# Asking for the expert weights from two engines' queues instead of one

**Profiler page.** The page is one execution under the profiler, slowest core; times in us unless marked ns, Lnnn a source line. Parts: engine busy times, 40 slices in busy tenths (PEclk is TensorE's granted clock), DMA queues, the critical chain, the costliest instruction groups (busy, mean ns, idle before and its releaser), DMA issues.

```text
span 2583.8 us, 25098 instructions
## 1 busy us (share of the span) xinstructions
PE 2246.1 (87%) x9986; PEld 1441.3 (56%) x9986; DVE 848.5 (33%) x1453; ACT 570.4 (22%) x825; POOL 300.7 (12%) x520
## 2 busy tenths in 40 slices
PE   7999899999899998989999996987778778777784
PEld 6646667787777877777887773332223222222221
DVE  3356666223655235656343233100000010000002
ACT  4101343323222232334332220110001000000002
POOL 0031000001332004430000000111111111111110
PEclk9999999999999999999999997999999999999998
DMA  4222212232222222124544568999999999999998
GB/s 177 65 73 82 74 66 82 82 98 90 77 79 89 94 95 82 61 83 160 186 163 130 183 223 353 416 412 414 415 414 415 414 414 415 415 413 415 410 412 317
DMA packets 139469, 584.94 MB, mean 226 GB/s; under 512 B 20224, under 2 KB 22400, under 8 KB 85984
## 3 DMA queue, kind: packets, MB, share of 16 engines
q1 hardware_dynamic: 117008, 526.56, 52.2%
q10 hardware_dynamic: 12288, 37.17, 3.8%
q0 software_dynamic: 10064, 19.66, 2.8%
HBM read 560.78 MB, written 39.85 MB: 232 GB/s over the span
## 4 chain that ended last, share of the span: by engine, by line
PE 54%; DMA 31%; DVE 7%; ACT 3%; issue 2%; POOL 1%; SPq 1%; ACTq 0%; DVEq 0%; POOLq 0%
PE bank L614 30%; DMA mem<-w_up 15%; DMA streamed<-w_up 13%; PE bank L635 10%; PE bank L835 6%; PE bank L743 2%; DMA mem<-x_rows,mem 2%; ACT parts L958 1%; DVE parts L1270 1%; SPq L415 1%; PE bank L790 1%; PE bank L794 1%; PE bank L729 1%; DVE mem L1452 1%; DVE mem L1373 0%
## 5 line engine op out<-in xcount | busy, mean ns | idle before, releaser
L614 PE MATMUL bank<-parts 128*128 128x512 f32 x3648 | 869.9, 398 | 19.1 <-ACT mem L1092 6.3
L614 PEld LDWEIGHTS bank<-parts 128*128 128x128 f32 x3648 | 694.4, 192 | 172.9 <-issue 10.1
L835 PE MATMUL bank<-mem 128*64 128x512 f32 (+1 forms) x892 | 415.3, 615 | 102.7 <-DMA mem<-w_up 69.0
L1270 DVE TENSOR_TENSOR parts<-mem,parts 128x1024 fp32r<-128x1024 f32 (+1 forms) x208 | 261.6, 1259 | 667.2 <-ACT parts L958 665.2
L836 PE MATMUL bank<-mem 128*64 128x512 f32 (+1 forms) x884 | 413.3, 617 | 0.0
L958 ACT ACTIVATE parts<-mem 128x1024 fp32r<-128x1024 f32 (+1 forms) x208 | 218.1, 1050 | 796.8 <-PE bank L614 485.3
L835 PE MATMUL bank<-streamed,mem 128*64 128x512 f32 x676 | 319.1, 619 | 81.1 <-DMA streamed<-w_up 60.5
L836 PE MATMUL bank<-streamed,mem 128*64 128x512 f32 x684 | 323.8, 621 | 0.0
L835 PEld LDWEIGHTS bank<-mem 128*64 128x64 f32 x892 | 121.4, 143 | 362.6 <-issue 343.0
L635 PE MATMUL bank<-parts 128*128 128x512 f32 x1152 | 265.4, 392 | 3.1 <-DVE parts L1270 3.1
L835 PEld LDWEIGHTS bank<-streamed,mem 128*64 128x64 f32 x676 | 90.9, 142 | 283.6 <-issue 275.0
(11 more groups left out here) (243 smaller groups left out, 1824.5 us busy)
## 6 DMA issues: line engine op xcount, KB each, us to landing
mem<-w_down SPq DMA_DIRECT2D x75, 1024.0 KB, 29.1
mem<-w_gate SPq DMA_DIRECT2D x70, 1024.0 KB, 28.0
mem<-w_up SPq DMA_DIRECT2D x69, 1024.0 KB, 28.3
mem<-w_in SPq DMA_DIRECT2D x136, 512.0 KB, 3.3
streamed<-w_up SPq DMA_DIRECT2D x59, 1024.0 KB, 28.8
streamed<-w_gate SPq DMA_DIRECT2D x58, 1024.0 KB, 28.5
streamed<-w_down SPq DMA_DIRECT2D x53, 1024.0 KB, 28.9
mem<-w_o SPq DMA_DIRECT2D x32, 512.0 KB, 3.7
```

The costliest lines, as they stand in the source:

```text
L614: last = nc.tensor.matmul(banks[bank + f][:, :], lhsT=ww[:, kk, f * P:(f + 1) * P], rhs=xx[:, k, :], start=k == 0 and i == 0, stop=k == CK ...
L835: nc.tensor.matmul(bank[0:R, :], lhsT=weights[0], rhs=first, start=k == 0, stop=k == ks - 1)
L1270: V.tensor_tensor(low, at(RING + n % SLOTS * CHUNK, width), high.bitcast(F32), ALU.subtract) \
```

**Starting point.**

| | before |
|---|---|
| measured time, median of 3 runs | 2581.98 us (2578.93 to 2583.94) |
| the profiled execution: its time | 2585.64 us |
| the profiled execution: its span | 2583.8 us |
| TensorE matmul busy | 2246.1 us (87%) |
| VectorE busy | 848.5 us (33%) |
| ScalarE busy | 570.4 us (22%) |
| GpSimd busy | 300.7 us (12%) |
| mean granted clock of TensorE | 0.963 |
| bytes moved by DMA | 584.94 MB, mean 226 GB/s |
| the DMA queue that SyncE asks on | 526.56 MB, 52.2% of 16 engines' span |

**Reference program.**

```python
D_MODEL, SEQ, N_EXPERTS, TOPK_EXP, D_EXPERT = 2048, 512, 32, 2, 512

def hier_moe(h, w_grp, b_grp, w_exp, b_exp, w_gate, w_up, w_down):
    ...
    order = jnp.argsort(eid)
    tok = order // TOPK_EXP
    xs = t[tok]
    sizes = jnp.bincount(eid, length=N_EXPERTS).astype(jnp.int32)
    a = lax.ragged_dot(xs, w_gate, sizes)
    u = lax.ragged_dot(xs, w_up, sizes)
    y = lax.ragged_dot(jax.nn.silu(a) * u, w_down, sizes)
    y = y * gate.reshape(-1)[order][:, None].astype(y.dtype)
    return jax.ops.segment_sum(y, tok, num_segments=n).reshape(b, s, d)
```

**Change tried.** The source of a piece is now found by a helper that both engines call. In its loop for the pieces from 23 on, SyncE leaves out those that go into a buffer which an up piece had. ScalarE asks for these on its own queue, four at the head of each tile, each after the same count of `e_done`. Since 23 is one less than two tiles of twelve, the piece that follows an up piece in its buffer is the gate piece of the same quarter, two tiles on: with this ring it is the gate pieces that ScalarE asks for, and SyncE keeps the up and down pieces. The first 23 pieces are still all asked for by SyncE. ScalarE's loop over the tiles, a loop of the engine before, is written out 32 times.

```diff
+        def expert_chunk(expert, c):
+
+            if c < E_IN:
+                w, rows = (w_gate, w_up)[c % 2], c // 2 * E_CK * P
+                return w[bass.ds(expert, 1), rows:rows + E_CK * P, :].rearrange("e (p k) n -> p (e k n)", p=P)
+            return w_down[bass.ds(expert, 1), :, :].rearrange("e (p k) n -> p k (e n)", p=P)[:, c - E_IN, :]
+
+        def reloaded(tile, c):
+
+            n = tile * E_CHUNKS + c + E_SLOTS
+            return (n // E_CHUNKS, n % E_CHUNKS, n % E_SLOTS) if n < N_EXP * E_CHUNKS else None
+
...
-                sp.dma_start(e_ring[slot], src).then_inc(e_loaded[slot], 16)
+                sp.dma_start(e_ring[slot], expert_chunk(expert, c)).then_inc(e_loaded[slot], 16)
...
             for n in range(E_SLOTS, N_EXP * E_CHUNKS):
                 tile, c = (n - E_SLOTS) // E_CHUNKS, (n - E_SLOTS) % E_CHUNKS
+                if c < E_IN and c % 2:
+                    continue
                 sp.wait_ge(e_done, tile * E_STEPS + (c // 2 if c < E_IN else c - E_IN // 2) + 1)
                 load_expert(n // E_CHUNKS, n % E_CHUNKS, n % E_SLOTS)
...
+            def load_up(tile):
+
+                for q in range(E_IN // 2):
+                    load = reloaded(tile, 2 * q + 1)
+                    if load:
+                        expert, c, slot = load
+                        act.wait_ge(e_done, tile * E_STEPS + q + 1)
+                        act.dma_start(e_ring[slot], expert_chunk(expert, c)).then_inc(e_loaded[slot], 16)
+
...
-            with act.Fori(0, N_EXP) as tile:
+            for tile in range(N_EXP):
+                load_up(tile)
                 expert_tile(tile)
```

**Estimate beforehand.** Weight traffic was taken to bound the expert stage: 0 us from bytes, 0 us from ScalarE's 2.1 us and perhaps 1 us gained from a second queue filling small holes gave 2581 us, range 2568 to 2596 us.

**Effect.** Change in run time: +0.85%.

| | before | after |
|---|---|---|
| measured time, median | 2582.96 us (4 runs, 2578.93 to 2585.68) | 2605.89 us (4 runs, 2601.02 to 2608.58) |
| ratio, with its 95% interval | | 1.0085 (1.0070 to 1.0099) |
| the profiled execution: its time / its span | 2585.64 / 2583.8 us | 2601.02 / 2599.2 us |
| TensorE, VectorE busy | 2246.1, 848.5 us | 2266.6, 849.4 us |
| ScalarE, GpSimd busy | 570.4, 300.7 us | 530.9, 302.1 us |

The account below looks back on a forecast made before the run.

Parts of the forecast that it names:

- The weights bound the stage: Expert stage: weight traffic at 414 GB/s sets the pace, 32 tiles take about 972 us; the change contributes 0 us from bytes.
- the 30.4 us per tile: Expert stage: time for one tile's twelve pieces of 1,024 KB, 12.6 MB, at 414 GB/s.
- A request costs ScalarE 2.1 us: Head of each tile: four requests take about 8.4 us on ScalarE; the fourth delays Silu by about 2.1 us.
- SyncE's 2.10 us: SyncE's time to ask for an ordinary piece in the kernel before, taken as the cost of a request on ScalarE.
- The idle time of 7 us per tile: TensorE's wait for weights, 7.0 us per 30.4 us tile, was to absorb Silu's 2.1 us delay, adding 0 us.
- The gate pieces land early: Expert stage: gate pieces on ScalarE's queue land early and wait for their up pieces; the last byte stays in place.
- The end is unchanged: End of the stage: last up piece and down pieces stay on SyncE's queue, ScalarE asks for nothing there.
- The rival to slower: Each tile: ScalarE's four requests fill 30.3 us, Silu comes about 2 us too late, end near 2640 us; slower 0.22.
- The other rival: Weight traffic: a rate changed 1% by two mixed queues moves the end by 10 us, faster or slower; no own chance.
- the same: Whole kernel: outcome of no change in time, given a chance of 0.54, against faster 0.24 and slower 0.22.

**Why the prediction was wrong.**

The main cause: the second filled queue slowed GpSimd's gather of the next tile's rows from a median of 10.3 to 15.1 us, and the loop that holds the gather became what sets TensorE's pace. (The loop: VectorE's product that ends a tile lets GpSimd send the scatter and ask for the gather, TensorE transposes the gathered rows and makes the down steps, and they lead to the next such product.) TensorE waited for it 164.9 us in 30 tiles, where before it had waited 2.2 us for it and 158.6 us for weights. With the gather asked for half a tile earlier, and the requests still split, the kernel took 2590.26 us, 0.17% more than the kernel before on the same chip (ratio 1.0017, 1.0002 to 1.0031); the same edit in the kernel before changed nothing beyond the noise (2586.93 us, 1.0007, 0.9994 to 1.0020). Writing out ScalarE's loop, nothing else, cost nothing either (2587.40 us, 0.9999, 0.9986 to 1.0011).

In the middle of the stage a tile is no longer than before, so where 16 us come from (by the profiled executions, last product of the last tile at 2554.16 and 2569.72 us) is read from the products on VectorE that end the tiles (start us, us, the instruction). Kernel before:

```profile
1604.79 0.75 DVE L1685 TENSOR_SCALAR mem<-bank,mem 128x512 f32<-128x512 f32 x1 [7.23 <-PE bank L836]
...
1628.54 0.75 DVE L1685 TENSOR_SCALAR mem<-bank,mem 128x512 f32<-128x512 f32 x1 [7.23 <-PE bank L836]
...
1725.67 0.75 DVE L1685 TENSOR_SCALAR mem<-bank,mem 128x512 f32<-128x512 f32 x1 [7.23 <-PE bank L836]
...
2491.58 0.75 DVE L1685 TENSOR_SCALAR mem<-bank,mem 128x512 f32<-128x512 f32 x1 [7.23 <-PE bank L836]
```

The same places, kernel after:

```profile
1607.97 0.75 DVE L1704 TENSOR_SCALAR mem<-bank,mem 128x512 f32<-128x512 f32 x1 [8.87 <-PE bank L845]
...
1638.84 0.75 DVE L1704 TENSOR_SCALAR mem<-bank,mem 128x512 f32<-128x512 f32 x1 [9.13 <-PE bank L845]
...
1764.90 0.75 DVE L1704 TENSOR_SCALAR mem<-bank,mem 128x512 f32<-128x512 f32 x1 [9.37 <-PE bank L845]
...
2521.77 0.75 DVE L1704 TENSOR_SCALAR mem<-bank,mem 128x512 f32<-128x512 f32 x1 [10.24 <-PE bank L845]
2545.91 0.75 DVE L1704 TENSOR_SCALAR mem<-bank,mem 128x512 f32<-128x512 f32 x1 [7.39 <-PE bank L845]
2569.72 0.75 DVE L1704 TENSOR_SCALAR mem<-bank,mem 128x512 f32<-128x512 f32 x1 [7.23 <-PE bank L845]
```

Before, the first five intervals are 24.2 us in the mean: TensorE uses up the 23 pieces that were loaded ahead, while new ones stream in. Then it follows the weights, 31.9 us a tile, and ends 4.0 us behind the last. After, the gather's loop makes the first five 31.4 us, and the next 24 are 31.5 us. Only the last two are 24.0 us: ScalarE then has no more pieces to ask for, and the gather that ran beside one weight queue alone took 10.8 us. By parts: the first tile ends 3.2 us late, the first five intervals together are 36.1 us longer (156.9 against 120.9 us), the next 24 are 9.0 us shorter (756.9 against 765.9 us), the last two 14.6 us shorter (47.95 against 62.58 us). That is the 15.6 us. The stock in the ring was used up in the last two tiles, the final 22.2 us of them with next to no traffic beside it, instead of at the start.

Point by point:

- The weights bound the stage, and the change moves no byte: true before, and the rate stayed at 414 GB/s. The size was off: the 30.4 us per tile took the whole rate for weights. In the kernel before their queue moved 314.92 MB in the 795 us from 1725 us, 396 GB/s, so a tile of 12.58 MB takes 31.8 us.
- A request costs ScalarE 2.1 us, and Silu comes that much later: wrong. It cost 0.36 us (0.37 us at most in 120 requests). That SyncE's 2.10 us were spent on a queue already filled is likely, not shown. In the turn looked at, Silu's product was ready at 2217.7 us, 2.9 us before the gather landed, so nothing waited for ScalarE's requests.
- The idle time of 7 us per tile hides what is added, and all that is added is ScalarE's 2.1 us: this is the step that failed. It was right that about 7 us were free on TensorE in the middle of the stage; it was wrong that only ScalarE's time had to fit into them. What the second queue does to the gather was not in the sum at all. The gather's loop was 24.1 us before, 7 to 8 us less than a tile in the middle of the stage, but as long as one of the first five, where nothing was to spare. It grew to 30.6 us in the turn looked at: by 4.6 us in the gather, and by 1.9 us because TensorE, after 4.9 us of waiting, made the transposes and first down steps at half speed (8 transposes 1.98 us, not 1.23; a pair of down steps 0.85 us, not 0.43; granted clock 0.50 there, the 1.2 GHz level). That used up most of the slack in the middle and, above all, took away the fast first tiles.
- The gate pieces land early: right. They took 13.7 us instead of 28 us. It gained nothing: the up pieces of the same pairs took about 26 us, and TensorE waited for the gather, not for a pair.
- The end is unchanged since its pieces stay on SyncE's queue: wrong. The last weights landed at 2547.5 us, 2.7 us earlier than before, but TensorE had almost a whole tile still to do and ended 22.2 us behind them, not 4.0 us.
- The rival to slower, ScalarE's requests stalling for 7.58 us each and a time near 2640 us: it did not happen. The slower side came by another way, which the prediction did not name: a loop that holds no weight at all. The other rival, a changed rate of two mixed queues, did not happen either (414 GB/s from 2200 to 2400 us in both).
- The greatest chance was given to "the same", and the loss is only 0.85%. That it is so small is luck as far as the prediction goes: it had no term for the gather that could have bounded it.

The Trainium skill, "DMA: Bandwidth & Descriptors", section "Rules for kernel authors", says that spreading DMAs over issuing engines gives no bandwidth and saves only the time of asking. The trace agrees on the bandwidth: 414 GB/s before and after.

What was only argued: the 1.9 us of the half clock per turn are read from one tile of each trace, and no run kept the clock up by itself. A residue of 0.17 to 0.19% is left both with the gather asked for earlier and with ScalarE's requests moved to the middle of the tile (2589.77 us, ratio 1.0019), and its cause stays open. One candidate in the first of these: TensorE waited 26.4 us for Silu's product, against 12.5 us with all requests on SyncE's queue. In the kernel with the gather moved, its start and its length changed together, so how much of the recovery is due to either is not known.

**What to carry to other kernels.**

Here a second queue of bulk transfers moved no byte faster, as the engines were already filled; it changed who was served, and the small transfer that TensorE waited for paid. Before splitting a bulk stream, list each loop that holds a small DMA, with its turn time and its slack against the bulk's pace, and try the sum with a longer latency of that DMA: from one filled queue to two it grew here by 1.3 times (8.2 to 10.5 us) to 1.5 times (10.3 to 15.1 us). And look for the stretches where the bulk is not the limit, such as a stock of loaded buffers: there the hidden loop has the least slack, and what was lost there came back here as a tail.

**What the runs showed of the hardware.**

- The gather took 8.2 us beside one filled weight queue and 10.5 us beside two; queued behind a scatter it was 10.3 and 15.1 us (medians). In one tile's gather the same 288 packets of GpSimd's queue went out in 9.9 us beside one and in 14.7 us beside two, at 0.084 us of an engine's time for each packet both times.
- Asking for 1,024 KB took 0.36 us on ScalarE's queue. On SyncE's it took about 2.1 us in the median in the kernel before, where pieces took 28.7 us to land, and 0.33 us in the kernel after, where they took 26.1 us. With the gather asked for earlier and the requests split, pieces took 40.2 us to land on SyncE's queue, and its requests 2.1 us for up and 4.3 us for down pieces. So a request seems to last longer the more its queue already holds; no run changed that alone.
- After 4.9 us without work TensorE was granted 0.50 of its clock, the 1.2 GHz level, from 2220.5 to 2227 us; while it worked before the wait it had been at 1.00, the 2.4 GHz level. Eight transposes took 1.98 us at the low level and 1.23 us at the high one.
